# Forget heads: selecting matmuls on row halves, squares summed in two fp32r passes, later steps

## The edit

Three things. The matrix `pick_r` and the cumulated gate `cum_r` are laid out twice, in partitions 0 to 63 and 64 to 127, and the selecting matmul of the even head of a pair reads the first half and that of the odd head the second (64 rows each, where both read 128). The squares of q and k are split in a high and a low fp32r part (ACT copies, DVE subtracts) in a new step `fox_sq`, and the average over them is two fp32r matmuls (high and low) in place of one fp32 matmul. The steps `norm`, `fox_score`, `fox_scale`, `fox_turn` and `fox_pv` stand two slots later in the table.

```diff
     for p in range(PAIRS):
-        put(base + 8 * p + 5, "norm", 2 * p)
-        put(base + 8 * p + 9, "norm", 2 * p + 1)
         for half in range(2):
-            put(base + 8 * p + 23, "fox_pv", 2 * p + half)
+            put(base + 8 * p + 5 + 4 * half, "fox_sq", 2 * p + half)
+            put(base + 8 * p + 7 + 4 * half, "norm", 2 * p + half)
+            put(base + 8 * p + 25, "fox_pv", 2 * p + half)
         for j in range(8):
-            put(base + 8 * p + 14 + j // 2 * 2, "fox_score", 8 * p + j)
-            put(base + 8 * p + 15 + j // 2 * 2, "fox_scale", 8 * p + j)
-            put(base + 8 * p + 16 + j // 2 * 2, "fox_turn", 8 * p + j)
+            put(base + 8 * p + 16 + j // 2 * 2, "fox_score", 8 * p + j)
+            put(base + 8 * p + 17 + j // 2 * 2, "fox_scale", 8 * p + j)
+            put(base + 8 * p + 18 + j // 2 * 2, "fox_turn", 8 * p + j)
...
                         elif j in FOX_NORMS:
-                            pe.wait_ge(sq_ready, squares_by(j, 0))
+                            pe.wait_ge(sq_lo, j + 1)
...
                         for e in range(t):
-                            if j in FOX_NORMS:
-                                last = mm(ps[:, STAT, :], avg[:, 0, :], sq[:, j % 2, :], start=True, stop=True)
-                                continue
                             for a in range(2):
-                                last = mm(ps[:, STAT, 0:width], avg_r[:, 1, :], sq_r[:, a, e, 0:width],
+                                last = mm(ps[:, STAT, 0:width], avg_r[:, 0 if j in FOX_NORMS else 1, :],
+                                          sq_r[:, a, 1 if j in FOX_NORMS else e, 0:width],
                                           start=(e == 0 and a == 0), stop=(e == t - 1 and a == 1))
...
                         for e in range(2):
-                            mm(ps[:, SCORE + e, 0:P * (r + 1)], pick_r[:, head + e:head + e + 1].to_broadcast([P, P]),
-                               cum_r[:, 0:P * (r + 1)], start=False, stop=True).then_inc(sc_done, 1)
+                            rows = slice(FOX_DIM * e, FOX_DIM * (e + 1))
+                            mm(ps[:, SCORE + e, 0:P * (r + 1)], pick_r[rows, head + e:head + e + 1].to_broadcast([FOX_DIM, P]),
+                               cum_r[rows, 0:P * (r + 1)], start=False, stop=True).then_inc(sc_done, 1)
...
+                    elif what == "fox_sq":
+                        act.wait_ge(sq_ready, squares_by(j, 0))
+                        if j:
+                            act.wait_ge(stat_ready, sum_no["norm", j - 1] + 1)
+                        square_hi(j % 2, S, 1)
...
+                    elif what == "fox_sq":
+                        square_lo(j % 2, S, 1)
...
                     nc.vector.tensor_tensor(pick_r[:], ident[:, 0:FOX_HEADS], ident[:, 32:32 + FOX_HEADS], ALU.add)
+                    link(nc.vector.tensor_tensor(stat[:], ident[:, 64:64 + FOX_HEADS], ident[:, 96:96 + FOX_HEADS], ALU.add))
+                    nc.vector.tensor_tensor(pick_r[:], f(pick_r[:]), stat[:], ALU.add)
                     link(nc.vector.tensor_scalar(cum_r, mask_w, 0.0, None, ALU.mult))
                     link(nc.vector.tensor_copy(cum_r[0:FOX_HEADS, :], cum))
-                    nc.vector.tensor_tensor(cum_r[32:32 + FOX_HEADS, :], cum, f(cum_r[0:FOX_HEADS, :]),
+                    nc.vector.tensor_copy(cum_r[64:64 + FOX_HEADS, :], cum)
+                    nc.vector.tensor_tensor(cum_r[32:32 + FOX_HEADS, :], cum, f(cum_r[0:FOX_HEADS, :]), ALU.subtract)
+                    nc.vector.tensor_tensor(cum_r[96:96 + FOX_HEADS, :], cum, f(cum_r[0:FOX_HEADS, :]),
                                             ALU.subtract).then_inc(cum_ready, 1)
```

More of the change, by code:

```diff
@@ L417, in split_squares_by @@
         def split_squares_by(n, e):
-            return RET_HEADS * HEAD_TILES + KT + HEAD_TILES * (n - MK_NORMS[0]) + e + 1
+            return FOX_HEADS + RET_HEADS * HEAD_TILES + KT + HEAD_TILES * (n - MK_NORMS[0]) + e + 1
         def landed_by(b, k):
@@ L619, in _ @@
                             pe.wait_ge(stat_read, stat_no["mem_norm", 0])
-                        pe.wait_ge(sq_lo, RET_HEADS * HEAD_TILES + j + 1)
+                        pe.wait_ge(sq_lo, FOX_HEADS + RET_HEADS * HEAD_TILES + j + 1)
                         for a in range(2):
@@ L629, in _ @@
                         if j in RET_NORMS:
-                            pe.wait_ge(sq_lo, HEAD_TILES * (j - RET_NORMS[0] + 1))
+                            pe.wait_ge(sq_lo, FOX_HEADS + HEAD_TILES * (j - RET_NORMS[0] + 1))
                         elif j in FOX_NORMS:
-                            pe.wait_ge(sq_ready, squares_by(j, 0))
+                            pe.wait_ge(sq_lo, j + 1)
                         else:
@@ L832, in split_hi, with square_hi @@
                 run(w_split[:, 0, c % SPLIT, :], raw[:, c % RAW, :], ACT.Copy).then_inc(hi_ready, 1)
-            def square_hi(e, width):
-                run(sq_r[:, 0, e, 0:width], sq[:, e, 0:width], ACT.Copy).then_inc(sq_hi, 1)
+            def square_hi(e, width, slot):
+                run(sq_r[:, 0, slot, 0:width], sq[:, e, 0:width], ACT.Copy).then_inc(sq_hi, 1)
             def squares_of_x():
@@ L915, in after_chunk @@
                         act.wait_ge(sq_ready, squares_by(n, e))
-                        square_hi(e, width)
+                        square_hi(e, width, e)
                 elif kind == "ff":
@@ L1011, in _ @@
                         act.wait_ge(x_sq, KT + j + 1)
-                        square_hi(j % 2, M)
+                        square_hi(j % 2, M, j % 2)
                     elif what == "mem_norm":
@@ L1042, in _ @@
                         act.wait_ge(ret_sq, j + 1)
-                        square_hi(e, S)
+                        square_hi(e, S, e)
                     elif what == "ret_out":
@@ L1170, in _, with square_lo @@
             squares = [0]
-            def square_lo(e, width):
+            def square_lo(e, width, slot):
                 squares[0] += 1
                 dve.wait_ge(sq_hi, squares[0])
-                nc.vector.tensor_tensor(sq_r[:, 1, e, 0:width], sq[:, e, 0:width], f(sq_r[:, 0, e, 0:width]),
+                nc.vector.tensor_tensor(sq_r[:, 1, slot, 0:width], sq[:, e, 0:width], f(sq_r[:, 0, slot, 0:width]),
                                         ALU.subtract).then_inc(sq_lo, 1)
@@ L1239, in after_chunk @@
                     if n not in FOX_NORMS:
-                        square_lo(e, M if kind == "mk" else S)
+                        square_lo(e, M if kind == "mk" else S, e)
                 elif kind == "ff":
@@ L1319, in _ @@
                         nc.vector.tensor_tensor(dst[:, 1, :], dst[:, 1, :], rot2[:], ALU.add).then_inc(rotated_dve, 1)
+                    elif what == "fox_sq":
+                        square_lo(j % 2, S, 1)
                     elif what == "mem_sq":
-                        square_lo(j % 2, M)
+                        square_lo(j % 2, M, j % 2)
                     elif what == "mem_split":
@@ L1366, in _ @@
                                                 ALU.mult).then_inc(ret_gated, 1)
-                        square_lo(e, S)
+                        square_lo(e, S, e)
                     elif what == "ret_out":
```

## What the kernel has to compute

```python
log_f = jax.nn.log_sigmoid(ff + b_forget)                       # (S, 16)
q = rms_norm(heads(fq, 16), fox_q_norm)                         # per head, over 64 channels
k = rms_norm(heads(fk, 16), fox_k_norm)
cum = jnp.cumsum(log_f, axis=1)
logits = q @ k.T * 64 ** -0.5 + cum[t] - cum[s]                 # causal: s <= t
o = softmax(logits) @ v
```

## Where the time went without the edit

| | |
|---|---|
| time, median of 3 | 1265.8 us (1265.42 to 1265.83) |
| profiled execution | 1263.75 us, span 1261.9 us |
| busy: PE / PEld / DVE / ACT / POOL | 95% / 75% / 59% / 54% / 25% |
| mean granted TensorE clock | 0.982 |
| chain that ended last | PE 86%; ACT 4%; issue 3%; POOL 3%; DVE 2% |

### One profiled run, no edit

How to read it: one execution, slowest core, us unless ns; L and a number is a source line. 1 busy time by engine, 2 the same in 40 slices (tenths; PEclk the granted TensorE clock), 3 DMA queues, 4 the chain that set the end, 5 groups by cost and what they waited for, 6 DMA issues and landing times.

```text
span 1261.9 us, 16505 instructions
## 1 busy us (share of the span) xinstructions
PE 1192.9 (95%) x5511; PEld 945.7 (75%) x5511; DVE 740.4 (59%) x1054; ACT 679.8 (54%) x1033; POOL 320.3 (25%) x279
## 2 busy tenths in 40 slices
PE   7989999999999999999999999999957999999995
PEld 5766666658787777777888777777846888888884
DVE  4746656532323465543555554345366999999993
ACT  5446666662212243344535445632245888888883
POOL 3046555400001263442003453100001122222221
PEclk9999999999999999999999999999977999999998
DMA  6221111112323222223234521124375999999992
GB/s 236 98 68 50 51 34 51 51 34 101 100 101 109 84 83 84 76 84 111 89 100 133 168 71 63 50 77 162 106 266 184 366 381 392 384 385 378 386 376 27
DMA packets 57081, 194.07 MB, mean 154 GB/s; under 512 B 9280, under 2 KB 10048, under 8 KB 56896
## 3 DMA queue, kind: packets, MB, share of 16 engines
q1 hardware_dynamic: 51504, 183.13, 39.9%
q0 software_dynamic: 5232, 9.98, 3.4%
q10 hardware_dynamic: 288, 0.21, 0.1%
HBM read 189.61 MB, written 12.58 MB: 160 GB/s over the span
## 4 chain that ended last, share of the span: by engine, by line
PE 86%; ACT 4%; issue 3%; POOL 3%; DVE 2%; DMA 1%; ACTq 0%; POOLq 0%; SPq 0%; DVEq 0%
PE ps L565 39%; PE ps L772 21%; PE ps L558 11%; ACT work L824 2%; PE ps L654 2%; PE ps L674 2%; PE ps L685 1%; PE ps L698 1%; PE ps L573 1%; PE ps L749 1%; PE ps L722 1%; PE ps L657 1%; PE ps L637 1%; PE ps L547 1%; PE ps L710 1%
## 5 line engine op out<-in xcount | busy, mean ns | idle before, releaser
L565 PE MATMUL ps<-h_split,w_split 128*128 128x512 f32 x1752 | 444.9, 405 | 3.1 <-issue 1.5
L565 PEld LDWEIGHTS ps<-h_split,w_split 128*128 128x128 f32 x1752 | 325.4, 189 | 92.7 <-issue 27.3
L1167 DVE TENSOR_TENSOR w_split<-big,w_split 128x1024 fp32r<-128x1024 f32 x137 | 190.5, 1391 | 173.0 <-ACT w_split L824 171.7
L772 PE MATMUL ps<-h_split,o_split 128*128 128x512 f32 x1152 | 272.8, 395 | 3.9 <-DVE h_split L1522 2.4
L772 PEld LDWEIGHTS ps<-h_split,o_split 128*128 128x128 f32 x1152 | 216.0, 190 | 48.3 <-DVE h_split L1522 4.4
L824 ACT ACTIVATE h_split<-big 128x1024 fp32r<-128x1024 f32 (+1 forms) x200 | 207.6, 1043 | 80.1 <-PE ps L772 35.3
L1522 DVE TENSOR_TENSOR h_split<-big,h_split 128x1024 fp32r<-128x1024 f32 x192 | 230.5, 1222 | 22.1 <-ACT h_split L824 15.4
L824 ACT ACTIVATE w_split<-big 128x1024 fp32r<-128x1024 f32 x137 | 144.2, 1053 | 116.1 <-PE ps L565 57.2
L565 PE MATMUL ps<-o_split,w_split 128*128 128x512 f32 (+1 forms) x768 | 156.8, 363 | 1.1 <-DVE work L1238 0.9
L565 PEld LDWEIGHTS ps<-o_split,w_split 128*128 128x128 f32 x768 | 131.0, 188 | 23.9 <-issue 1.9
L824 ACT ACTIVATE work<-ps 128x512 f32<-128x512 f32 (+1 forms) x96 | 51.4, 541 | 120.6 <-PE ps L565 42.1
(11 more groups left out here) (204 smaller groups left out, 1181.7 us busy)
## 6 DMA issues: line engine op xcount, KB each, us to landing
big<-in_experts SPq DMA_DIRECT2D x192, 512.0 KB, 6.9
big<-in_w SPq DMA_DIRECT2D x137, 512.0 KB, 3.3
big<-in_xT SPq DMA_DIRECT2D x4, 512.0 KB, 7.2
big<-in_x SPq DMA_DIRECT2D x1, 2048.0 KB, 7.8
out_x<-big SPq DMA_DIRECT2D x4, 512.0 KB, 4.0
h<-big SPq DMA_DIRECT2D x4, 512.0 KB, 6.6
work<-in_decay POOLq DMA_DIRECT2D x4, 256.0 KB, 2.9
big<-in_memT SPq DMA_DIRECT2D x1, 1024.0 KB, 5.5
```

Of the source, the lines that this page charges most:

```text
L565: last = mm(out, w[:, k * P:(k + 1) * P], x[:, a, k, :], start=(k == 0 and n == 0), stop=(k == KT - 1 and n == 2))
L772: last = mm(ps[:, first_bank + half, :], x[:, a, kk, :], w[:, half * 512:(half + 1) * 512], start=(kk == 0 and n == 0), stop=(kk == depth ...
L1167: nc.vector.tensor_tensor(w_split[:, 1, c % SPLIT, :], raw[:, c % RAW, :], f(w_split[:, 0, c % SPLIT, :]), ALU.subtract).then_inc(lo_ready, 1)
```

## Expected

The prediction took TensorE to bound the forget heads' stage, busy nine tenths of it. It summed 6.2 + 4.7 - 0.5, about 10.4 us saved, to 1255.4 us, range 1251.5 to 1260.5.

## Timing with the edit

Slower: a run takes 3.9% more time than it did.

| | before | after |
|---|---|---|
| time, median | 1265.72 us (1265.42 to 1265.83) | 1315.78 us (1312.89 to 1315.9) |
| profiled execution, its span | 1263.75 us, 1261.9 us | span 1313.9 us |
| mean granted TensorE clock | 0.982 | 0.961 |

The ratio is 1.0393, 95% interval 1.0379 to 1.0406: the kernel is 50.1 us slower, where about 10 us less were forecast. From the page of the kernel after: busy tenths in 40 slices, and the chain that ended last.

What follows compares the result with a forecast made beforehand.

Steps and rivals of the forecast that it cites:

- moving the slots makes no new wait: Forget heads' stage: work taken from PE should come off the end almost in full if the moved slots make no new wait.
- Half a microsecond: The 0.5 us subtracted from the savings of 6.2 and 4.7 us in the forecast's sum.
- the distance from a sum to the copy of the tile two chunks on: Tightest new distance, waiting for GpSimd: 10.2 us against four slots of some 2.6 us; costs DVE at most fractions of a microsecond.
- the added splits: Splits of the squares: 16 copies on ACT and 16 subtractions on DVE, some 0.6 us each, on engines with free time.
- both engines have about half their time free: Claim that ACT and DVE have room for the added copies, subtractions and a few operations at the gate.
- The two savings: On PE in the forget stage: 6.2 us from 16 sums of squares, 4.7 us from selecting matmuls of 32 pairs.
- the term: Selecting matmuls on separate row halves run side by side: 0.147 us at the mean 320 columns, times 32 pairs, 4.7 us.
- The way to the other side: Late GpSimd holds up DVE, PE waits 0.8 us in 16 chunks, selecting matmuls don't overlap: about 1272 us; slower 0.04.

## Afterwards

### Why the prediction was wrong

The prediction said 1255.4 us (1251.5 to 1260.5); the kernel took 1315.8 us, 50.1 us more than before, not 10.4 less.

**The main cause.** The norms moved into the last slot of a chunk. ACT walks its steps in order, so it computed the seed of the reciprocal root (1.9 us) in front of the squares and the weight split of the chunk that had just ended. The gain copy on DVE waited for those squares, 44.8 us in all, 2.5 or 2.7 us for each of the last eleven chunks, and everything behind it came late: DVE's weight split (stretched from about 1.2 to 2.3 us, because it now ran beside GpSimd's refinement), the reduction of the next pair's first scores, the exponentials, and behind them on ACT the copy of the last turned rows that PE needs for the product with the values. PE waited 3.5 to 4.7 us there in six of the eight pairs. With that seed alone run behind the chunk-end work, and every step in the slots of the change, the kernel took 1263.34 us: 52.4 us came back, the whole loss and a little more.

**The step that failed: moving the slots makes no new wait.** Half a microsecond was taken off the gain for everything that the change adds; the waits cost more than 50 us. The prediction looked for a new wait in one place, the distance from a sum to the copy of the tile two chunks on, through GpSimd's 10.2 us, and called it fractions of a microsecond. In the changed kernel this distance shows only at the start, where ACT's seed waited for GpSimd twice (10.8 us in all) and the gain copy behind ACT. There the added splits, which were put at nothing, made PE wait as well: 6.3 us in three sums, where it had waited 3.9 us for GpSimd before the first scores. From the third pair on the gain copy waited for ACT alone. The neighbours in the slot were not looked at: "both engines have about half their time free" is true of the mean (ACT 52% and DVE 59% busy after, no more than before) and says nothing of what stands in front of what. The kernel before, with only the two-slot shift, took 1315.83 us, so the shift is all of it. With scores, turns and values shifted by four slots instead of two, and norms left, it took 1269.36 us: place within the chunk counts, not lateness. Shifted by two with the norms left it took 1274.01 us, so the score steps in the boundary slot cost 8.4 us by themselves, and the other 42 came only with the norms in their late slots as well. The norms moved alone were not run; that it is their seed rests on the kernel with the seed moved.

**Links of the chain, each worth much, not to be added.** With DVE's weight split moved behind the score reduction the changed kernel took 1287.94 us; with GpSimd's refinement left out, 1287.63 us. Each gives back 28 us, more than half, though neither removes the first link. With the split moved the wait was 3.2 us in most pairs, and the eight products with the values took 24.1 us where the changed kernel took 31.5, so that a shorter wait gave back more than itself. With turns ahead of scores on all engines, 1301.76 us: the wait moved from the values to the turns.

**The clock was left out of the sum.** Between 100 and 300 us the granted clock was 1.00 before and 0.89 after. Behind a wait of 4.66 us the 16 matmuls of the values took 4.54 us at a granted clock of 0.50, the lower of the two levels, 1.2 GHz against 2.4, where they take 2.37 at full clock: 2.2 us for a pair. A pair took 159.04 to 189.27 = 30.2 us against 22.9: 4.3 us more wait at the values, 2.2 us of clock there and 0.4 us in the six projection matmuls behind (2.02 us where they took 1.65), 1.9 us in the waits of PE for the score reduction and the scaled rows (1.18 and 0.70), less about 1.5 us saved (0.8 in two sums, 0.7 in four blocks). That is the whole of the 7.3 us.

**What was right.** The two savings are real. The first was forecast as 0.39 us for each sum of squares. From the start of a sum over the six projection matmuls behind it to the next scores it is 124.27 - 121.94 = 2.33 us before and 151.42 - 149.49 = 1.93 us after, 0.40 us less. The scores that end these stretches, before and after:

```profile
124.27 0.92 PE L654 MATMUL ps<-work 64*128 64x384 f32 x4
```

```profile
151.42 0.49 PE L652 MATMUL ps<-work 64*128 64x128 f32 x4
```

The selecting matmuls on row halves run side by side, as forecast. Two of 384 columns, 629 ns each in the mean, cover 0.64 us together:

```profile
140.01 0.64 PE L656 MATMUL ps<-sq_r,pick_r 64*128 64x384 f32 x2
```

The block is shorter by it: from the first score matmul of a 384-column block to the first transpose, the kernel after takes 140.58 - 139.56 = 1.02 us and the kernel before 125.57 - 124.27 = 1.30. That matches what the Trainium skill, TensorEngine Tiling (Array Packing), section Key Properties, says, that different tiles can load and multiply in parallel. Alone, this part made the kernel 3.9 us faster (1261.04 us), where the term was 4.7. That the two are so near is in part luck: a block gave 0.21 us where 0.15 was reckoned, and the gain came in five of the seven distances between pairs. With the shift in place the changed matmuls and splits gave nothing (1315.78 us with them, 1315.83 without), as PE waited 4.66 us before the values where it waited 3.68. And the changed matmuls with the seed mended are worth only about 2 us in the whole (ratio 0.9981, 0.9972 to 0.9991); in that kernel's profile the wait before the values is 1.32 us in place of 0.32, and one of 4.17 us with its low clock remains.

**The way to the other side** was named as 0.8 us in each chunk by a late GpSimd, 1272 us. Its place (DVE held up in front of split and reduction) was right. Its cause showed only in the first two pairs, and its size was far too small.

### What to carry to other kernels

When a step is moved in a static schedule, list for each in-order engine what it now stands in front of, and what waits for that; a step without a deadline (the seed) should go behind one that other engines wait for (the squares). Mean busy shares can't price this. Check as well which engine's burst now falls together with another's, and count a wait of several microseconds on PE with the slow stretch that can follow it.

### What was not expected of the hardware

DVE and GpSimd stretch each other more than expected. DVE's weight split (two inputs in SBUF) took 1224 ns in the mean in the kernel with the seed moved, where it ends before GpSimd starts (one runs from 136.19 to 137.42 us, GpSimd starts at 138.14), and up to 2.36 us beside GpSimd's tensor operations in the changed kernel. DVE's scaling of 128 columns took up to 1.24 us in the changed kernel and 0.29 us in the one without GpSimd's refinement. GpSimd's own scaling of 512 columns took 1.47 us beside the split (155.82 us) and 0.62 us in most of the kernel before. The Trainium skill, SBUF — State Buffer, section Who interferes with whom, says that a DVE instruction with two SBUF inputs contends with a GpSimd instruction that reads SBUF; for the weight split the trace agrees.

How the matmuls ran behind a wait went with how long PE had stood idle, but not with that alone. Behind 1.3 us of waiting the values took 2.37 us in seven of the eight pairs of the kernel with the seed moved; in the same kernel, behind 4.17 us, they took 4.54:

```profile
228.92 2.37 PE L673 MATMUL ps<-big 128*64 128x128 f32 x16 [1.31 <-ACT big L823]
255.07 4.54 PE L673 MATMUL ps<-big 128*64 128x128 f32 x16 [4.17 <-ACT big L823]
```

Behind 3.2 us, with the weight split moved behind the reduction, they took 2.37 in two pairs and 3.3 to 4.0 in three; behind 3.68 or 3.69 us, with the shift alone, 3.68 in one pair and 4.53 in four. What else counts these runs don't tell.
